# Another order of slots for the recurrent weight chunks, with the third and fourth split ahead of attention's last output

**Profiler page.** The page is one execution under the profiler, slowest core; times in us unless marked ns, Lnnn a source line. Parts: engine busy times, 40 slices in busy tenths (PEclk is TensorE's granted clock), DMA queues, the critical chain, the costliest instruction groups (busy, mean ns, idle before and its releaser), DMA issues.

```text
span 2529.6 us, 42494 instructions
## 1 busy us (share of the span) xinstructions
PE 2472.6 (98%) x15323; PEld 2210.0 (87%) x15323; DVE 1610.5 (64%) x2680; ACT 1358.0 (54%) x2001; POOL 710.5 (28%) x373
## 2 busy tenths in 40 slices
PE   7999999999999999999999999999999999999998
PEld 5789987888899998899988899988899987899987
DVE  6567776665576664377785765573577766756653
ACT  4456664664377772244444576652344444776732
POOL 4235530000047760200000177720200000477600
PEclk8989999999999999999999999999999999999999
DMA  7321113333423323322223333333222233233232
GB/s 158 99 62 35 34 35 92 84 92 97 118 80 119 104 80 105 99 64 80 72 83 89 100 101 101 101 101 99 80 79 76 70 92 109 72 119 112 80 100 71
DMA packets 352570, 223.89 MB, mean 89 GB/s; under 512 B 57393, under 2 KB 350573, under 8 KB 352365
## 3 DMA queue, kind: packets, MB, share of 16 engines
q1 hardware_dynamic: 349404, 218.02, 29.7%
q10 hardware_dynamic: 2960, 3.22, 0.4%
HBM read 212.86 MB, written 2.10 MB: 85 GB/s over the span
## 4 chain that ended last, share of the span: by engine, by line
PE 80%; DVE 11%; ACT 4%; issue 4%; DVEq 0%; DMA 0%; ACTq 0%; POOL 0%
PE psA L1238 16%; PE psB L1261 14%; PE psA L999 13%; PE psA L1261 10%; PE psB L999 9%; PE psA L1497 6%; PE psB L1497 5%; PE psO L1126 2%; PE psB L1083 1%; PE psB L1107 1%; DVE b L2166 1%; DVE b L2355 1%; DVE b L2185 1%; DVE b L2239 1%; DVE b L1847 1%
## 5 line engine op out<-in xcount | busy, mean ns | idle before, releaser
L1238 PE MATMUL psA<-b,b 128*128 128x512 f32 x2448 | 569.8, 394 | 6.4 <-DVE b L2136 3.6
L1238 PEld LDWEIGHTS psA<-b,b 128*128 128x128 f32 x2448 | 460.6, 189 | 113.1 <-issue 7.0
L999 PE MATMUL psA<-b,b 128*128 128x256 f32 x3168 | 396.7, 283 | 4.2 <-DVE b L2185 2.3
L999 PEld LDWEIGHTS psA<-b,b 128*128 128x128 f32 x3168 | 384.9, 191 | 8.8 <-issue 4.7
L1261 PE MATMUL psB<-b,b 128*128 128x512 f32 (+4 forms) x1626 | 367.9, 384 | 8.4 <-DVE b L1993 5.2
L1261 PEld LDWEIGHTS psB<-b,b 128*128 128x128 f32 (+2 forms) x1626 | 299.6, 196 | 68.6 <-DVE b L1993 5.4
L926 POOL TENSOR_TENSOR b<-b 128x1024 f32<-128x1024 f32 x33 | 80.4, 2437 | 980.2 <-DMA b<-in_w_ffn_in 691.4
L1261 PE MATMUL psA<-b,b 128*128 128x512 f32 x1356 | 324.7, 394 | 0.0
L3058 ACT ACTIVATE b<-b 128x1024 fp32r<-128x1024 f32 x231 | 244.3, 1058 | 140.2 <-PE psB L999 76.5
L1261 PEld LDWEIGHTS psA<-b,b 128*128 128x128 f32 x1356 | 252.5, 188 | 54.4 <-issue 1.0
L999 PE MATMUL psB<-b,b 128*128 128x256 f32 x2376 | 298.6, 282 | 0.0
(11 more groups left out here) (320 smaller groups left out, 3372.7 us busy)
## 6 DMA issues: line engine op xcount, KB each, us to landing
b<-in_w_in SPq DMA_DIRECT2D x296, 256.0 KB, 3.0
b<-in_w_ffn_in SPq DMA_DIRECT2D x88, 512.0 KB, 5.8
b<-in_w_ffn_out SPq DMA_DIRECT2D x64, 256.0 KB, 3.0
b<-in_w_out SPq DMA_DIRECT2D x48, 256.0 KB, 3.0
b<-in_w_gate SPq DMA_DIRECT2D x22, 512.0 KB, 4.5
b<-in_w_up SPq DMA_DIRECT2D x22, 512.0 KB, 6.5
b<-in_w_down SPq DMA_DIRECT2D x32, 256.0 KB, 3.2
b<-in_w_ffn_out SPq DMA_DIRECT2D x32, 192.0 KB, 2.6
```

The source lines that it names most:

```text
L999: i = nc.tensor.matmul(banks[x][:, p * half_t:(p + 1) * half_t], w[:, wh, at:at + P], rhs[x][:, xh, j, :], start=first and j == 0 and p == ...
L1238: i = mm(dst, w[:, wh, kt * P:(kt + 1) * P], rhs(xh, kt), start=first and kt == 0 and n == 0, stop=last and kt == kts - 1 and n == 2)
```

**Old kernel.**

- median of 3 runs: 2534.55 us (2532.75 to 2535.22)
- profiled execution, its own time: 2532.51 us
- its span: 2529.6 us
- TensorE matmuls busy: 2472.6 us (98%)
- VectorE busy: 1610.5 us (64%)
- ScalarE busy: 1358.0 us (54%)
- GpSimd busy: 710.5 us (28%)
- chain that ended last, by engine: PE 80%, DVE 11%, ACT 4%, issue 4%

**Task.**

```python
def _layer(x, ...):
    h = _rmsnorm(x, norm1_g)
    proj = h @ w_in
    ...
    lru_x = proj[..., o3:o4]
    lru_gate = proj[..., o4:o5]
    merge_g = jax.nn.sigmoid(proj[..., o5:].reshape(B, T, 2, D_MODEL))
    ...
    attn = _nsa(q, k_cmp, v_cmp, k_slc, kv[:, :, 3], k_win, kv[:, :, 5], nsa_g)
    lru = _rglru_branch(lru_x, lru_gate, conv_w, conv_b, lru_wa, lru_ba, lru_wi, lru_bi, lru_lambda)
    merged = merge_g[:, :, 0] * (attn @ w_o_attn) + merge_g[:, :, 1] * (lru @ w_o_lru)
    x = x + merged @ w_out
    h2 = _rmsnorm(x, norm2_g)
    return x + (jax.nn.silu(h2 @ w_gate) * (h2 @ w_up)) @ w_down

def _rglru_branch(xb, gate, conv_w, conv_b, wa, ba, wi, bi, lam):
    xc = lax.conv_general_dilated(xb, conv_w, ...) + conv_b
    xr = xc.reshape(B, T, LRU_BLOCKS, LRU_BW)
    r = jax.nn.sigmoid(jnp.einsum('btnk,nkj->btnj', xr, wa).reshape(B, T, W) + ba)
    i = jax.nn.sigmoid(jnp.einsum('btnk,nkj->btnj', xr, wi).reshape(B, T, W) + bi)
    log_a = -LRU_C * r.astype(jnp.float32) * jax.nn.softplus(-lam.astype(jnp.float32))
    a = jnp.exp(log_a)
    b = jnp.sqrt(-jnp.expm1(2.0 * log_a)) * (i * xc).astype(jnp.float32)
    _, h = lax.associative_scan(_lin_combine, (a, b), axis=1)
    return h.astype(xb.dtype) * jax.nn.gelu(gate)
```

**Modification.**

`lru_slot(c)` replaces c mod 3. Chunk 2 goes to the slot of chunk 0 and chunk 3 to that of chunk 1; chunk 4 is the first in `extra`. At chunks 38 and 42 the rotation skips one slot, so that chunks 42 to 47 have the slots they had before. `lru_before(c)` names the chunk that last used the slot, on which the rounding waits: two chunks back for 2, 3, 38, 39, 42 and 43, five back for 40 and 44, none for 4, three for the others. Chunks 2 and 3 are split ahead of `out_hi(7)` and `out_lo(7)`; TensorE waits for the latter itself ahead of chunk 3. In the first row tile `softplus` moves behind the remainder of chunk 4.

```diff
--- before.py
+++ after.py
@@ -400,6 +400,13 @@
 
         slots2 = [extra[:, :, :], half(0), half(1)]
         slots1 = [half(0), half(1), extra[:, :, :]]
+
+        def lru_slot(c):
+            return (c + (c >= 2) + (c >= 38) + (c >= 42)) % 3
+
+        def lru_before(c):
+            return max((b for b in range(c) if lru_slot(b) == lru_slot(c)), default=None)
+
         slots_wo = [slots1[w] for w in (0, 1, 0, 1, 2, 0, 1, 2)]
 
         def quad_slot(c):
@@ -1427,7 +1434,7 @@
 
                 pe.wait_ge(w_lo.sem, w_lo.at(C_LRU + c))
                 pe.wait_ge(drained.sem, drained.at(T_LRU + c - 4))
-                w = slots1[c % 3]
+                w = slots1[lru_slot(c)]
                 for kt in range(KT):
                     if last is not None and kt == KT - 1:
                         pe.wait_ge(lb_dve.sem, lb_dve.at(last))
@@ -1449,6 +1456,8 @@
                         pair_output(7)
                 if m == KT - 1:
                     lru_products(m)
+                if m == 0:
+                    pe.wait_ge(ol_dve.sem, ol_dve.at(7))
                 lru_proj(4 * m + 3, lambda h, kt: attnT[:, h, kt, :])
                 if m < KT - 1:
                     lru_products(m)
@@ -1999,6 +2008,8 @@
                 unit(U + 2, [], [], [(c_sums, n)] + [(weight_lo1, 1)] * last)
                 unit(U + 3, [], [(query, n + 2)] * (n < 6), [(c_lo, n)])
             scaled(31)
+            weight_lo1(2)
+            weight_lo1(3)
             out_lo(7)
 
             v.memset(bd[:, :, :, :].bitcast(F32), 0.0).then_inc(lw_dve.sem, 1)
@@ -2071,21 +2082,20 @@
                 dve.wait_ge(lb_act.sem, lb_act.at(m, "out_hi"))
                 v.tensor_tensor(lruT[:, 1, m, :], u_[:, :], hi_f(lruT[:, 0, m, :]), ALU.subtract).then_inc(lb_dve.sem, 1)
 
-            weight_lo1(2)
             for m in range(KT):
                 if m:
                     lru_mix(m - 1)
                     weight_lo1(4 * m + 2)
                     lru_ratio(m - 1)
                 lru_taps(m)
-                weight_lo1(4 * m + 3)
-                if m == 0:
-                    softplus()
                 if m:
+                    weight_lo1(4 * m + 3)
                     lru_scan(m - 1)
                 lru_drain(4 * m + 1, gl[m % 2])
                 lru_lo(m)
                 weight_lo1(4 * m + 4)
+                if m == 0:
+                    softplus()
                 if m:
                     lru_output(m - 1)
                 lru_drain(4 * m + 2, mg)
@@ -2876,9 +2886,11 @@
                 if c == 0:
                     act.wait_ge(w_hi.sem, w_hi.at(C_LRU - 1))
                 act.wait_ge(wload[c % RAW], (C_LRU + c) // RAW * 32 + 32)
-                if c != 2:
-                    act.wait_ge(used.sem, used.at(C_LRU + c - (2 if c < 2 else 3)))
-                ac(slots1[c % 3][:, 0], wraw[:, c % RAW], ACT.Copy).then_inc(w_hi.sem, 1)
+                if c < 2:
+                    act.wait_ge(used.sem, used.at(C_LRU + c - 2))
+                elif lru_before(c) is not None:
+                    act.wait_ge(used.sem, used.at(C_LRU + lru_before(c)))
+                ac(slots1[lru_slot(c)][:, 0], wraw[:, c % RAW], ACT.Copy).then_inc(w_hi.sem, 1)
 
             for n in range(8):
                 U, last = 4 * n, n == 7
@@ -2908,6 +2920,8 @@
                 c_hi(n)
                 if not last:
                     exps(U + 5)
+            weight_hi1(2)
+            weight_hi1(3)
             out_hi(7)
 
 
@@ -2961,17 +2975,18 @@
                 act.wait_ge(lb_dve.sem, lb_dve.at(m, "out"))
                 lru_step(ac(lruT[:, 0, m, :], u_[:, :], ACT.Copy))
 
-            weight_hi1(2)
+            weight_hi1(4)
             for m in range(KT):
                 if m:
                     lru_gated(m - 1)
                     weight_hi1(4 * m + 2)
                     lru_rates(m - 1)
-                weight_hi1(4 * m + 3)
                 if m:
+                    weight_hi1(4 * m + 3)
                     lru_root(m - 1)
                 lru_inputs(m)
-                weight_hi1(4 * m + 4)
+                if m:
+                    weight_hi1(4 * m + 4)
                 lru_gelu(m)
                 if m:
                     lru_output_hi(m - 1)
```

**After the run.** About level: a run takes 0.34% less time than it did.

| | before | after |
|---|---|---|
| median time | 2534.29 us | 2526.23 us |
| lowest to highest | 2531.30 to 2536.39 us | 2523.65 to 2527.96 us |
| span of the profiled execution | 2529.6 us | 2523.7 us |
| that execution's own time | 2532.51 us | 2526.56 us |
| TensorE matmuls busy | 2472.6 us | 2473.4 us |

The ratio is 0.9966, with a 95% interval from 0.9958 to 0.9974. The kernel is 8.06 us faster by the medians.

What follows compares the result with a forecast made beforehand. TensorE was taken to set the kernel's end around the end of attention; 5.2 us of idle plus 2.5 us of clock made 7.7 us, less some tenths for delayed copies, giving 2527.0 us, range 2524.5 to 2530.5.

Steps and rivals of the forecast that it cites:

- That the wait would go, worth 5.2 us: At the end of attention, TensorE would go from the last output straight into chunk 2, saving 5.2 us of idle.
- That the clock would hold, worth 2.5 us more: Behind attention's end, without the idle, the 54 products would take 12.5 us, 2.5 less than before.
- That nothing behind would hand it back: After the seam, TensorE is busy throughout from 420 to 660 us, so the saving would not be lost.
- the strongest way to a slower kernel: Blocked splits of chunks 38, 39, 42, 43 hold TensorE 2 us each, clock falls: about 2536 us; slower given 0.05.
- That some tenths would be lost to the later copies of the output: At attention's end, chunk 3's split delays the output's remainder by some 0.1 us; some tenths come off 7.7 us.

**Why the prediction was right.**

The prediction was 2527.0 us, with a range from 2524.5 to 2530.5; the kernel took 2526.23 us, 8.06 less than the 2534.29 before. The main cause is one wait of TensorE. Before, it had nothing to do for 5.22 us at the end of attention, until the third weight chunk had been rounded by ScalarE and its remainder taken by VectorE behind the copies of attention's last output; and with that idle the granted clock fell, so that the next 54 products took 14.98 us. After, the chunk is ready 5 us early, TensorE goes on without a pause, and the same 54 products take 12.30 us. The 5.22 and 2.68 us make 7.90 in the two profiled executions, where the medians differ by 8.06.

- *That the wait would go, worth 5.2 us.* It did. With the new slots alone, the splits left where they were, the wait was 5.3 us, the 54 products took 14.95 us, and the kernel took 2533.52 us: ratio to before 0.9998 (0.9989 to 1.0008). It is the earlier split that counts, and the slots are its condition.
- *That the clock would hold, worth 2.5 us more.* It did, and the 54 products took 2.68 us less, of which the clock's part is 2.2. Before, the granted clock was 0.50 over 404 to 408 us, the 1.2 GHz level, 0.81 over 408 to 412, and 1.00, the 2.4 GHz level, behind that; after, it was 1.00 throughout. By the Trainium skill, "TensorE: Matmul & The Clock Gate", section "Part 1: The HAM clock gate", idle of TensorE halves its clock and activity brings it back; these rows agree, 0.50 behind 5.2 us of idle. With the old wait filled by 22 useless products the next 54 took 12.77 us at 1.00, so the idle itself, and not the work around it, made the clock fall, and it cost 2.2 us. The other 0.5 us are not the clock's: about half is that the first product overlaps the output's last where nothing waits, and most of the rest goes with the slot that the chunk lies in. The prediction had neither, and that its 2.5 came so near is in part luck. In the filled kernel the whole time did not fall, 2534.73 us, since a new wait 1.1 ms later took the gain back; so the clock's share is shown by the trace of that stretch alone. The whole time of the change bears out that more than the idle was won: 5.22 us alone would be a ratio of 0.9979, and the measured 0.9966 has an interval from 0.9958 to 0.9974.
- *That nothing behind would hand it back.* So it was: from chunk 4 to the end of the recurrent part it takes 252.05 us after and 252.16 before, from there to the end 1858.12 and 1857.98. The four chunks (38, 39, 42 and 43) that have only one chunk's time for their split, which were the strongest way to a slower kernel, cost no wait: TensorE is busy for all of 420 to 660 us, and the four splits were ready about 3 us ahead of need. The price given to that way, about 2536 us, does not follow from its own terms: four waits of 2 us, each with 2.5 us for the clock, are 18 us, and less the 7.7 saved that is about 2545 us.
- *That some tenths would be lost to the later copies of the output.* This step missed. The remainder of the output did begin about 0.1 us later, behind chunk 3's, but TensorE reads it only for chunk 3, some 4 us after it is there. The sum of 7.7 us was taken down to about 7.5 for it (2534.55, the median of three runs, less 2527.0), and 7.9 were measured at the seam.

Of the change's parts, chunk 2's early split carries the gain. With chunk 3 split behind the output, the recurrent part took 264.4 us, against 264.3 with the whole change; the kernel took 2527.70 us, and the 1.5 us over the whole change are unexplained. With softplus back ahead of chunk 4's remainder the part took 264.6 us, in one execution of 2529.21 us, most of whose excess lies ahead of the part.

**What to carry to other kernels.**

Where a bound engine changes from one part of a program to the next, look for work that stands in another engine's queue behind the last result of the old part but does not depend on it; a weight split of 2.3 us, moved ahead, took away 5.2 us of wait. What kept it back was where its buffer lay, so ask which buffer comes free first. Add to a long wait of TensorE what its clock loses behind it: taking away 5.2 us of idle gave 7.9, 2.2 of it by the clock, while a pause of 1.5 us cost 1.8, with the clock at 1.00.

**What the runs showed of the hardware that was not expected.**

- Products put into TensorE's queue had a price far away. With 22 more, a wait of 1.8 us that no other engine ended appeared 1.1 ms later, the clock fell to 0.83 for a stretch, and the rest of the span grew by 3.8 us; with four longer ones the wait was 0.8 us and the growth 1.1. The kernel before and the other variants show no such wait. That the length of the instruction stream causes it is argued from this, not shown.
- The clock during attention, where TensorE pauses often, differs from one execution to the next with the same instructions: over 340 to 388 us the mean granted clock was 0.96 before, 0.89 after and 0.86 with softplus moved back, and the end of attention's last output lay at 399.25, 401.24 and 403.77 us. One profiled span is thus good to some microseconds only, and a gain of 8 us is better read from event to event within a trace. That these differences are chance was not tested by itself: the four traces of the kernel before and its variants read 0.96, 0.96, 0.93 and 0.93, the four of the changed kernel and its variants 0.93, 0.89, 0.89 and 0.86, though the instructions up to there are the same. If the change did cost some 2 us there, the medians should differ by about 6 us and not by 8.06; but their interval is about 2 us wide to either side and does not exclude it.
- Loads moved together landed later. After the change the two loads of 256 KB for the recurrent gates ran beside the load of chunk 7, which the earlier split of chunk 3 had let go at 402.11 us: one landed after 6.4 us instead of 3.6, and ScalarE waited 2.0 us for it. With chunk 3 split behind the output, the load of chunk 7 began at 406.26 us, and the same two landed after 3.5 us each. The remainder of chunk 4 was ready at 411.83 us, 1.7 ahead of need.
- At a granted clock of 1.00 the pace of the products differed with the slot: those of chunk 4, in `extra`, started 230 to 238 ns apart after the change, most of chunk 5's, in a half of `wsp`, 226 to 228 ns. What makes the difference was not tested.
